# A hybrid attention and mixture-of-experts layer: first weight block loaded in two halves with the second rows of x between them, and transposes of later rows inside running products

## The chip, the core and the metric

The kernel runs on one core of one Trainium2 chip. The time is the device time of one execution in microseconds (us). A core has TensorE (PE, with its weight loads PEld), VectorE (DVE), ScalarE (ACT), GpSimd (POOL) and SyncE (SP), which here only issues transfers. All data are float32. In the trace one float32 product or transpose leaves two records, so "x16" on PE is eight instructions.

## The reference, cut to what matters

256 tokens of width 1024, with 16 meta tokens in front (272 rows), go through one layer. First a mixer: one input projection feeds forgetting attention and sparse latent attention side by side; both are gated, merged and projected. Then a mixture of 32 experts, of which each token uses 4. At the end an RMS norm.

```python
h = concatenate([meta_tokens, x])
xn = rms_norm(h, norm_mix_g)
proj = xn @ w_in                   # 1024 x 4076: qa ka va fa cq ckv kr kidx iw ga gb
o_a = fox_attention(qa, ka, va, cumsum(log_sigmoid(fa + b_forget)))
o_b = dsa_attention(latent queries and keys from cq, ckv, kr, kidx, iw)   # top 64 keys
merged = sigmoid(ga) * (o_a @ w_branch_a) + sigmoid(gb) * (o_b @ w_branch_b)
h = h + merged @ w_out
h = h + moe(rms_norm(h))           # per expert: x @ w_gate_up, clamped SwiGLU, @ w_down
out = rms_norm(h)[16:]
```

The part that the change touches is the start of `xn @ w_in`: the narrow columns fa, cq, ckv, kr, kidx and iw, 492 of them, called mid.

## The kernel before, in words

The 272 rows are three tiles: tile 0 and tile 1 are the first and second 128 rows of x, tile 2 the 16 meta rows. For each tile t, `input_rows(t)` on TensorE transposes the scaled rows, 128 features (a chunk) at a time, into two banks of four chunks each, named `("xT", t, 0)` and `("xT", t, 1)`; VectorE copies each bank to `xnT`, multiplied by the norm's gain (L855). Ahead of that, ScalarE squares and sums the rows (L632), takes the root (L634), and VectorE scales them (L870 to L874). Then `mid_block(t, s)` multiplies the 8 chunks of tile t with weight block s, one half of mid's columns (246 columns each; 8 products of 128x246). Blocks 0 and 1 lie in slots 0 and 1 of a ring of weight slots.

The order on TensorE is the order in which the code is written: rows 0, block 0 on tile 0, rows 1, block 0 on tile 1, rows 2, block 1 on tiles 0 and 1, then the meta rows (`meta_strips`, L1360) and the wide columns (`feature_major`, L1379). A TensorE instruction that waits holds up all those behind it. SyncE issues the transfers in the order written (L446 to L467), all on one queue: first rows of x, the identity, block 0, second rows of x, meta rows, block 1, and then the next blocks. GpSimd waits for block 1 (L599) before it issues its own loads, so that they don't compete with the first ones.

Banks of PSUM go round in six (`ROT`) by the list of jobs (`mixer_jobs`). `fill_begin` waits until a bank is empty, `wait_emptied(pe, name)` waits until a bank's contents have been copied out, `loaded(s)` waits for slot s. The change touches the load of block 0 (L448), the load of the second rows of x (L449) and `mid_block` with its callers (L1329 to L1350). After the mixer, the experts' weights stream through four wide slots in the same memory; a slot is refilled as soon as the products that read it are done.

Of the kernel before, what the change touches and what calls it, by code (L numbers as in the profile page):

```python
# [24 lines left out]
CH = D // P  # L25
# [18 lines left out]
C_QA, C_KA, C_VA, C_MID = 0, 512, 1024, 1536  # L44
MID = 8 + QRANK + KVRANK + ROPE + ID + IH
# [91 lines left out]
def build(nc, x, meta, w_in, b_forget, w_uq, w_uk, w_uv, w_qidx, kln_g, kln_b, w_a, w_b, w_out,  # L137
# [10 lines left out]
    with ctx:  # L148
# [3 lines left out]
        def sem(name):  # L152
            return ctx.enter_context(nc.semaphore(name))
# [128 lines left out]


        s_x = [sem(f"x_tile{t}_loaded") for t in range(3)]
        s_vec = sem("feature_vectors_loaded")
        s_vec2 = sem("latent_vectors_loaded")
        s_idn = sem("identity_loaded")
# [8 lines left out]
        slot_loaded = [sem(f"slot{n}_loaded") for n in range(NSLOT)]  # L296
# [83 lines left out]
        def job_bank(name):  # L380
            return bank[JOB[name] % ROT]

        def fill_begin(pe, name):

            n = JOB[name]
            if n >= ROT:
                pe.wait_ge(emptied[n % ROT], n // ROT)

        def fill_end(last, name):
            last.then_inc(filled[JOB[name] % ROT], 1)  # L390
# [7 lines left out]
        def wait_emptied(eng, name):  # L398
            eng.wait_ge(emptied[JOB[name] % ROT], JOB[name] // ROT + 1)
# [14 lines left out]
        def slot(n):  # L414

            return ring[:, (n % NSLOT) * SLOT:(n % NSLOT + 1) * SLOT]
# [7 lines left out]
        w_in_v = w_in[0].rearrange("(c p) n -> p c n", p=P)  # L424

        def load(sp, n, dst, src):

            if n >= NSLOT:
                wait_filled(sp, LAST_READ[n - NSLOT])
            sp.dma_start(dst, src).then_inc(slot_loaded[n % NSLOT], 16)  # L430

        def in_cols(sp, n, col, width):
            load(sp, n, slot(n)[:, 0:CH * width].rearrange("p (c n) -> p c n", c=CH),
                 w_in_v[:, :, col:col + width])
# [10 lines left out]
        def _(sp):  # L445
            sp.dma_start(h1[:, 0:D], x[0, 0:P, :]).then_inc(s_x[0], 16)  # L446
            sp.dma_start(kst[:, 0:P], consts[:, 0:P]).then_inc(s_idn, 16)
            in_cols(sp, 0, C_MID, MID // 2)  # L448
            sp.dma_start(h1[:, D:2 * D], x[0, P:2 * P, :]).then_inc(s_x[1], 16)  # L449
            sp.dma_start(xs[0:META, 2 * D:3 * D], meta).then_inc(s_x[2], 16)  # L450
            in_cols(sp, 1, C_MID + MID // 2, MID // 2)
            for k in range(2):
# [169 lines left out]
        def _(sc):  # L622
# [6 lines left out]
            for t, (rows, _) in enumerate(TILES):  # L629
                sc.wait_ge(s_x[t], 16)  # L630
                src = h1[:, t * D:(t + 1) * D] if t < 2 else xs[0:META, 2 * D:3 * D]
                sc.activation(qtok[0:rows, 0, :], src, ACT.Square, accum_out=st[0:rows, t:t + 1]).then_inc(s_ss, 1)  # L632
                sc.wait_ge(s_ms, t + 1)
                sc.activation(st[:, 3 + t:4 + t], st[:, 3 + t:4 + t], ACT.Sqrt).then_inc(s_sd, 1)  # L634
# [208 lines left out]
        def _(dve):  # L843
# [155 lines left out]
            for i in range(len(ITEMS) + 2):  # L999
# [21 lines left out]
                if i >= 2:  # L1021
                    k = i - 2
                    _, t, h = ITEMS[k]
                    pair = k // 4
                    if pair >= 2:

                        dve.wait_ge(s_pv, pair - 1)
                    wait_filled(dve, ("PT", k))
                    src = job_bank(("PT", k))
                    dst = pT[2 * (pair % 2) + h % 2]  # L1030
                    v.tensor_copy(dst[0:META, 384 + t * P:384 + (t + 1) * P], src[0:META, 256:384])
                    empty_end(v.tensor_copy(dst[:, t * P:t * P + (t + 1) * P], src[:, 0:(t + 1) * P]), ("PT", k))
# [255 lines left out]
        def _(pe):  # L1288
            mm = nc.tensor.matmul
            tr = nc.tensor.transpose  # L1290
            def loaded(n):

                pe.wait_ge(slot_loaded[n % NSLOT], 16 * (n // NSLOT + 1))
# [4 lines left out]
            def win(n, width=256):  # L1298
                return slot(n)[:, 0:CH * width].rearrange("p (c n) -> p c n", c=CH)
# [14 lines left out]
            def input_rows(t):  # L1314

                rows = TILES[t][0]
                pe.wait_ge(s_xs, t + 1)
                for n in range(2 if t < 2 else 1):
                    name = ("xT", t, n)
                    fill_begin(pe, name)  # L1320
                    for c in range(4 if t < 2 else CH):
                        ins = tr(job_bank(name)[:, c * rows:(c + 1) * rows],
                                 xs[0:rows, t * D + (4 * n + c) * P:t * D + (4 * n + c + 1) * P],
                                 ident[0:rows, 0:rows])
                    fill_end(ins, name)

            half = MID // 2

            def mid_block(t, s):  # L1329

                rows, col = TILES[t]
                name = ("mid", t)
                if s == 0:
                    for n in range(2):
                        wait_emptied(pe, ("xT", t, n))
                    fill_begin(pe, name)
                loaded(s)
                for c in range(CH):
                    ins = mm(job_bank(name)[:, s * half:(s + 1) * half], xnT[:, c, col:col + rows],
                             win(s, half)[:, c, :], start=c == 0, stop=c == CH - 1)  # L1340
                if s == 1:
                    fill_end(ins, name)

            input_rows(0)
            mid_block(0, 0)
            input_rows(1)
            mid_block(1, 0)
            input_rows(2)
            mid_block(0, 1)
            mid_block(1, 1)  # L1350

# [16 lines left out]
            n = V_ROWS - V_Q  # L1368
# [579 lines left out]
```

## Time and profile before

| | |
|---|---|
| median of 3 runs | 1167.86 us (1166.9 to 1169.16) |
| the profiled execution: its own time | 1166.38 us |
| its span | 1164.6 us |
| mean granted TensorE clock | 0.987 |
| TensorE busy | 1103.6 us (95%) |
| VectorE, ScalarE, GpSimd busy | 332.2, 203.7, 14.2 us |
| bytes moved | 433.66 MB, mean 372 GB/s |

The busy share is a mean over stages with different limits; a stage has to be looked at by itself. In a line of a timeline, the first number is the start and the second the length in us; the number in square brackets is how long the engine had been idle before it and what ended that. The time from a transfer's issue to its landing is measured from the start of the issuing instruction.

### The profile page before, as it was taken

How to read it: one execution, taken by the hardware profiler on the slowest of the kernel's cores; microseconds unless marked ns; L12 is line 12 of the kernel's file. 1: busy time of each engine (PE TensorE's matmuls, PEld its weight loads, DVE VectorE, ACT ScalarE, POOL GpSimd, SP SyncE). 2: the span in 40 equal slices, each digit the busy share in tenths (PEclk: the TensorE clock that was granted, in tenths of full speed). 3: DMA queues.
4: the chain of work that ended last, by engine and by line, in shares of the span. 5: the costliest groups of instructions: out<-in, count | busy, mean ns of one | idle time of the engine just before them, and what ended most of it. 6: DMA issues, size and time to landing. Idle time of an engine off the chain costs nothing. (4 is left out here: it accounts for less than half of the span.)

```text
span 1164.6 us, 13608 instructions
## 1 busy us (share of the span) xinstructions
PE 1103.6 (95%) x5490; PEld 528.7 (45%) x5490; DVE 332.2 (29%) x774; ACT 203.7 (17%) x359; POOL 14.2 (1%) x27
## 2 busy tenths in 40 slices
PE   8999999999999999898989998989898989899997
PEld 6878888554343434343434343334333434343433
DVE  2256442231333131313131313131313131313223
ACT  2437772031101010101010101010101010101012
POOL 3010000000000000000000000000000000000000
PEclk9999999999999999999989999999999999999999
DMA  9813336959999999999999999999999999999994
GB/s 309 277 37 110 108 110 272 377 209 422 421 431 430 432 432 432 431 432 432 432 432 431 431 431 431 431 432 431 432 432 432 431 432 432 432 431 432 425 427 170
DMA packets 39734, 433.66 MB, mean 372 GB/s; under 512 B 3144, under 2 KB 19682, under 8 KB 23188
## 3 DMA queue, kind: packets, MB, share of 16 engines
q1 hardware_dynamic: 38144, 429.45, 88.1%
q0 software_dynamic: 960, 2.30, 0.6%
q10 hardware_dynamic: 596, 1.45, 0.4%
q8 instruction: 23, 0.38, 0.1%
q14 instruction: 11, 0.09, 0.0%
HBM read 432.13 MB, written 1.05 MB: 372 GB/s over the span
## 5 line engine op out<-in xcount | busy, mean ns | idle before, releaser
L1730 PE MATMUL psum<-arena 128*64 128x512 f32 x1016 | 229.4, 606 | 11.5 <-DMA arena<-in_w_gate_up 11.5
L1730 PE MATMUL psum<-ring,arena 128*64 128x512 f32 x968 | 218.5, 606 | 10.1 <-DMA ring<-in_w_gate_up 10.1
L1730 PEld LDWEIGHTS psum<-arena 128*64 128x64 f32 x1016 | 72.2, 139 | 161.1 <-issue 143.0
L1730 PEld LDWEIGHTS psum<-ring,arena 128*64 128x64 f32 x968 | 68.6, 139 | 152.7 <-issue 148.9
L1746 PE MATMUL psum<-ring,arena 128*64 128x512 f32 x544 | 120.5, 595 | 10.8 <-DMA ring<-in_w_down 8.5
L1192 DVE TENSOR_TENSOR arena<-psum,biasT 128x512 f32<-128x512 f32 x64 | 44.3, 692 | 295.4 <-PE psum L1702 291.0
L855 DVE TENSOR_TENSOR arena<-psum,vT 128x512 f32<-128x512 f32 (+1 forms) x42 | 28.5, 681 | 338.0 <-PE psum L1629 327.3
L1746 PE MATMUL psum<-arena 128*64 128x512 f32 x480 | 106.3, 595 | 10.7 <-DMA arena<-in_w_down 10.7
L769 ACT ACTIVATE arena<-psum 128x1024 f32<-128x1024 f32 x32 | 32.8, 1024 | 333.3 <-PE psum L1730 319.9
L1216 DVE TENSOR_TENSOR h<-h,psum 128x1024 f32<-128x1024 f32 x64 | 75.3, 1218 | 16.0 <-PE psum L1771 14.0
L1746 PEld LDWEIGHTS psum<-ring,arena 128*64 128x64 f32 x544 | 41.9, 137 | 77.9 <-issue 77.9
L1746 PEld LDWEIGHTS psum<-arena 128*64 128x64 f32 x480 | 35.8, 137 | 71.2 <-issue 65.6
L776 ACT ACTIVATE arena<-arena 128x512 f32<-128x512 f32 x32 | 20.2, 630 | 266.1 <-DVE arena L1200 266.1
L1771 PE MATMUL psum<-kst,wr 64*128 64x512 f32 x256 | 63.6, 615 | 1.6 <-ACT kst L786 1.6
L1629 PEld LDWEIGHTS psum<-arena 128*128 128x128 f32 x512 | 58.4, 192 | 12.9 <-issue 12.9
L1629 PE MATMUL psum<-arena 128*128 128x128 f32 x512 | 61.4, 278 | 0.0
L1579 PE MATMUL psum<-arena,ring 128*128 128x256 f32 x256 | 60.5, 379 | 0.0
L786 ACT ACTIVATE kst<-psum 128x512 f32<-128x512 f32 x32 | 19.1, 597 | 216.7 <-PE psum L1746 216.7
L1579 PEld LDWEIGHTS psum<-arena,ring 128*128 128x128 f32 x256 | 46.2, 190 | 5.7
L1702 PEld LDWEIGHTS psum<-kst,arena 128*128 128x128 f32 x256 | 27.4, 141 | 25.4 <-issue 24.3
L1702 PE MATMUL psum<-kst,arena 128*128 128x128 f32 x256 | 35.0, 280 | 0.8 <-ACT arena L769 0.8
L1771 PEld LDWEIGHTS psum<-kst,wr 64*128 64x128 f32 x256 | 22.2, 186 | 22.6 <-issue 20.8
(233 smaller groups left out, 762.8 us busy)
## 6 DMA issues: line engine op xcount, KB each, us to landing
arena<-in_w_gate_up SPq DMA_DIRECT2D x28, 4096.0 KB, 30.9
ring<-in_w_gate_up SPq DMA_DIRECT2D x27, 4096.0 KB, 31.2
arena<-in_w_down SPq DMA_DIRECT2D x14, 4096.0 KB, 30.0
ring<-in_w_down SPq DMA_DIRECT2D x12, 4096.0 KB, 30.0
ring<-in_w_in SPq DMA_DIRECT2D x14, 1024.0 KB, 11.9
arena<-in_w_gate_up SPq DMA_DIRECT2D x13, 1024.0 KB, 14.9
arena<-in_w_gate_up SPq DMA_DIRECT2D x5, 2048.0 KB, 24.9
ring<-in_w_down SPq DMA_DIRECT2D x10, 1024.0 KB, 15.8
```

The source lines that it names most:

```text
L769: sc.activation(gl.rearrange("q (b j p) -> q b j p", p=P, j=DN_ROWS), banks(home, home + 2).rearrange("q (b p j) -> q b j p", p=P, j=DN_ROWS),
L776: sc.activation(sg, glu, ACT.Sigmoid, scale=1.702).then_inc(s_sig, 1)
L786: sc.activation(yr, bank[1], ACT.Copy).then_inc(s_y, 1)
L855: return v.tensor_tensor(dst, src, vec.unsqueeze(2).broadcast_to([P] + cols), ALU.mult)
L1192: return v.tensor_tensor(dst.rearrange("p (m j) -> p m j", m=8), src, bias[:, m:m + 8, cols(e, 1)].broadcast_to([P, 8, CAP]), ALU.add)
L1216: v.tensor_tensor(half, half, banks(4 + 2 * t, 6 + 2 * t), ALU.add).then_inc(s_acc[t], 1)
L1579: ins = mm(job_bank(name)[:, 0:SEQ], win(8 + m // 2)[:, c, (m % 2) * P:(m % 2 + 1) * P], xnT[:, c, META:KEYS], start=c == 0, stop=c == CH - 1)
L1629: ins = mm(bank[k][:, c * P:(c + 1) * P], hs[:, t, (4 * k + c) * P:(4 * k + c + 1) * P], pick[:, t, :], start=t == 0, stop=t == 1)
L1702: ins = tr(bank[home + m // 4][:, (m % 4) * P:(m % 4 + 1) * P], gl[:, m * P:(m + 1) * P], ident)
L1730: ins = mm(bank[home + n][h * CAP:(h + 1) * CAP, :], xg[:, c, e * CAP:(e + 1) * CAP], w[:, h * D + n * 512:h * D + (n + 1) * 512], start=c ...
L1746: ins = mm(bank[1][n * CAP:(n + 1) * CAP, :], act[:, c * CAP:(c + 1) * CAP], w[:, n * 512:(n + 1) * 512], start=first, stop=last)
L1771: ins = mm(bank[4 + 2 * t + n], pickgT[n * CAP:(n + 1) * CAP, t * P:(t + 1) * P], yr[n * CAP:(n + 1) * CAP, :], start=True, stop=True)
```

## The change

Block 0 is loaded by two transfers, chunks 0 to 3 and chunks 4 to 7, with the second rows of x between them; the first half counts on a semaphore of its own. `mid_block` gets a range of chunks, so that a block on a tile can be computed in two pieces. The transposes of tile 1 stand behind the fifth chunk of block 0 on tile 0, those of the meta rows behind the sixth chunk of block 0 on tile 1. The wait for the slot stands ahead of chunk 4, and the waits for the copies of a tile's two banks stand ahead of chunk 0 and chunk 4.

```diff
+        s_first = sem("first_half_of_first_weights_loaded")
...
-            in_cols(sp, 0, C_MID, MID // 2)
+            first = slot(0)[:, 0:CH * (MID // 2)].rearrange("p (c n) -> p c n", c=CH)
+            half = CH // 2
+            sp.dma_start(first[:, 0:half, :], w_in_v[:, 0:half, C_MID:C_MID + MID // 2]).then_inc(s_first, 16)
             sp.dma_start(h1[:, D:2 * D], x[0, P:2 * P, :]).then_inc(s_x[1], 16)
+            sp.dma_start(first[:, half:CH, :], w_in_v[:, half:CH, C_MID:C_MID + MID // 2]).then_inc(slot_loaded[0], 16)
             sp.dma_start(xs[0:META, 2 * D:3 * D], meta).then_inc(s_x[2], 16)
...
-            def mid_block(t, s):
+            def mid_block(t, s, c0=0, c1=CH):
 
                 rows, col = TILES[t]
                 name = ("mid", t)
-                if s == 0:
-                    for n in range(2):
-                        wait_emptied(pe, ("xT", t, n))
+                if s == 0 and c0 == 0:
                     fill_begin(pe, name)
-                loaded(s)
-                for c in range(CH):
+                    pe.wait_ge(s_first, 16)
+                for c in range(c0, c1):
+                    if c == CH // 2 or s == 1:
+                        loaded(s)
+                    if s == 0 and c % 4 == 0:
+                        wait_emptied(pe, ("xT", t, c // 4))
                     ins = mm(job_bank(name)[:, s * half:(s + 1) * half], xnT[:, c, col:col + rows],
                              win(s, half)[:, c, :], start=c == 0, stop=c == CH - 1)
-                if s == 1:
+                if s == 1 and c1 == CH:
                     fill_end(ins, name)
 
             input_rows(0)
-            mid_block(0, 0)
+            mid_block(0, 0, 0, 5)
             input_rows(1)
-            mid_block(1, 0)
+            mid_block(0, 0, 5, CH)
+            mid_block(1, 0, 0, 6)
             input_rows(2)
+            mid_block(1, 0, 6, CH)
             mid_block(0, 1)
             mid_block(1, 1)
```

On TensorE, from the transposes of tile 0 to the first products with block 1, before. 128x128 rows are transposes of x (eight to a tile), 128x16 those of the meta rows, 128x246 are products of `mid_block`:

```order
L1322 MATMUL psum<-kst,arena 128x128 x7
L1339 MATMUL psum<-ring,arena 128x246 [waits slot0_loaded,bank2_emptied,bank1_emptied]
L1339 MATMUL psum<-ring,arena 128x246 x7
L1322 MATMUL psum<-kst,arena 128x128 [waits x_scaled]
L1322 MATMUL psum<-kst,arena 128x128 x7
L1339 MATMUL psum<-ring,arena 128x246 [waits bank0_emptied,slot0_loaded,bank5_emptied,bank4_emptied]
L1339 MATMUL psum<-ring,arena 128x246 x7
L1322 MATMUL psum<-kst,arena 128x16 [waits bank1_emptied,x_scaled]
L1322 MATMUL psum<-kst,arena 128x16 x7
L1339 MATMUL psum<-ring,arena 128x246 [waits slot1_loaded]
```

and the same place now, where line numbers are those of the changed kernel:

```order
L1326 MATMUL psum<-kst,arena 128x128 x7
L1345 MATMUL psum<-ring,arena 128x246 [waits bank1_emptied,first_half_of_first_weights_loaded]
L1345 MATMUL psum<-ring,arena 128x246 x3
L1345 MATMUL psum<-ring,arena 128x246 [waits bank2_emptied,slot0_loaded]
L1326 MATMUL psum<-kst,arena 128x128 [waits x_scaled]
L1326 MATMUL psum<-kst,arena 128x128 x7
L1345 MATMUL psum<-ring,arena 128x246 x3
L1345 MATMUL psum<-ring,arena 128x246 [waits bank4_emptied,first_half_of_first_weights_loaded,bank0_emptied]
L1345 MATMUL psum<-ring,arena 128x246 x3
L1345 MATMUL psum<-ring,arena 128x246 [waits bank5_emptied,slot0_loaded]
L1345 MATMUL psum<-ring,arena 128x246
L1326 MATMUL psum<-kst,arena 128x16 [waits bank1_emptied,x_scaled]
```

The first product now waits for one bank and half a block, the fifth for the other bank and the other half. The transposes of the second rows moved ahead of three products, those of the meta rows ahead of two.

On SyncE's queue at the start of the kernel, before:

```order
L446 DMA h<-in_x 128x1024
L447 DMA kst<-consts 128x128
L430 DMA ring<-in_w_in 128x8x246
L449 DMA h<-in_x 128x1024
L450 DMA arena<-in_meta_tokens 16x1024
```

and now:

```order
L447 DMA h<-in_x 128x1024
L448 DMA kst<-consts 128x128
L451 DMA ring<-in_w_in 128x4x246
L452 DMA h<-in_x 128x1024
L453 DMA ring<-in_w_in 128x4x246
L454 DMA arena<-in_meta_tokens 16x1024
```

The second rows of x stand behind half of block 0 instead of the whole of it, and the queue is one instruction longer.

## Rows read from the trace of the kernel before

**Rows 1.** The page's chain that ended last, by engine.
```profile
PE 29%; DMA 18%; ACT 0%; issue 0%; DVE 0%; SPq 0%; ACTq 0%; DVEq 0%
```

**Rows 2.** Stages: length, busy of PE, PEld, DVE, ACT, POOL; clock, DMA share, GB/s.
```profile
5.00:16.00 11.00, 7.40 (x40) 5.47 (x39) 4.93 (x13) 3.12 (x8) 1.46 (x3) 1.00 1.06 336
...
29.00:60.00 31.00, 31.00 (x150) 26.16 (x150) 8.12 (x37) 14.53 (x38) 0.00 (x0) 1.00 0.84 262
60.00:100.00 40.00, 39.39 (x242) 28.97 (x241) 26.28 (x95) 18.33 (x45) 3.89 (x8) 1.00 0.26 79
100.00:186.00 86.00, 86.00 (x488) 70.03 (x486) 39.66 (x184) 63.47 (x110) 0.00 (x0) 1.00 0.29 99
186.00:253.00 67.00, 65.31 (x278) 44.46 (x276) 19.13 (x53) 12.17 (x15) 0.00 (x0) 1.00 0.77 312
253.00:430.00 177.00, 176.77 (x886) 70.14 (x884) 47.40 (x83) 18.69 (x28) 0.00 (x0) 1.00 1.00 423
430.00:1156.00 726.00, 677.93 (x3269) 267.46 (x3266) 181.42 (x303) 66.02 (x106) 0.00 (x0) 0.98 0.99 424
```

**Rows 3.** Timeline of SyncE's queue, 0 to 3 us: start, length, instruction.
```profile
1.20 0.41 SPq L447 DMA_DIRECT2D kst<-consts  x1
1.66 0.43 SPq L430 DMA_DIRECT2D ring<-in_w_in  x1
2.13 0.58 SPq L449 DMA_DIRECT2D h<-in_x  x1
2.75 0.78 SPq L450 DMA_DIRECT2D arena<-in_meta_tokens  x1
```

**Rows 4.** Transfers issued in 1 to 3.4 us: KB each, us to landing.
```profile
ring<-in_w_in SPq DMA_DIRECT2D x1, 984.0 KB, 8.1
...
kst<-consts SPq DMA_DIRECT2D x1, 64.0 KB, 3.4
...
h<-in_x SPq DMA_DIRECT2D x1, 512.0 KB, 9.2
...
arena<-in_meta_tokens SPq DMA_DIRECT2D x1, 64.0 KB, 8.8
```

**Rows 5.** Timeline of all engines, 4 to 21 us.
```profile
7.07 1.09 PE L1322 MATMUL psum<-kst,arena 128*128 128x128 f32 x8 [0.42 <-DVE arena L874]
7.83 1.29 DVE L855 TENSOR_TENSOR arena<-psum,vT 128x512 f32<-128x512 f32 x2 [0.67 <-PE psum L1322]
...
9.91 3.56 PE L1339 MATMUL psum<-ring,arena 128*128 128x246 f32 x16 [1.75 <-DMA ring<-in_w_in]
11.32 1.06 ACT L632 ACTIVATE arena<-h 128x1024 f32<-128x1024 f32 x1 [5.29 <-DMA h<-in_x]
...
13.93 1.09 PE L1322 MATMUL psum<-kst,arena 128*128 128x128 f32 x8 [0.46 <-DVE arena L874]
14.54 0.58 POOL L601 DMA_DIRECT2D bfor<-in_b_forget  x1 [12.04 <-DMA ring<-in_w_in]
14.62 1.29 DVE L855 TENSOR_TENSOR arena<-psum,vT 128x512 f32<-128x512 f32 x2 [0.75 <-PE psum L1322]
...
16.02 3.56 PE L1339 MATMUL psum<-ring,arena 128*128 128x246 f32 x16 [0.99 <-DVE arena L855]
...
16.44 0.79 DVE L874 TENSOR_SCALAR arena<-arena,st 16x1024 f32<-16x1024 f32 x1
...
20.10 6.92 PE L1339 MATMUL psum<-ring,arena 128*128 128x246 f32 x32
```

**Rows 6.** The fifth weight block: issue, time to landing, and its first use.
```profile
L430 SPq DMA_DIRECT2D ring<-in_w_in x1: 3273/3273/3273, 11.2 to 11.2; - x1
...
DMA to landing us min/median/max: 19.9/19.9/19.9
...
44.59 7.61 PE L1379 MATMUL psum<-arena,ring 128*128 128x256 f32 x34
```

## The prediction

> **What bounds the kernel now.** I read the chain of waits first, then the stages, then the front of the kernel instruction by instruction. The chain [rows 1] is made of TensorE and of DMA alone. The table by stage [rows 2] says where each of them limits. From 430 us to 1156 us the DMA share is 0.99 at 424 GB/s and TensorE has gaps: the weights of the experts set the pace there. From 29 us to 430 us TensorE is busy in nearly all of every stretch (31.00 of 31.00, 39.39 of 40, 86.00 of 86, 65.31 of 67, 176.77 of 177), so what ends earlier at 29 us can make all of this start earlier, and with it the freeing of the slots into which the experts are loaded. The change lies in the stretch from 5 us to 16 us, the one of the front where TensorE has holes: 7.40 busy of 11.00.
>
> The holes are in the front's timeline [rows 5], in square brackets. The transposes of the first 128 rows of x run from 7.07 to 8.16 us. The first projection starts at 9.91, 1.75 us later, and what it waited for is the load of the first weight block. It ends at 13.47; 0.46 us are lost until the second rows of x are scaled. Their transposes run from 13.93 to 15.02; 0.99 us are lost until VectorE has copied them out. Together 1.75 + 0.46 + 0.99 = 3.20 us, and no edit at this place can give more than that. From 8.16 us to 20.10 us, where the products with the second weight block begin, are 11.94 us, so the work in between is 11.94 - 3.20 = 8.74 us.
>
> **The landings.** Start on the queue [rows 3] plus time to landing [rows 4]: constants 1.20 + 3.4 = 4.60 us; first weight block (984 KB) 1.66 + 8.1 = 9.76; second rows of x (512 KB) 2.13 + 9.2 = 11.33; meta rows 2.75 + 8.8 = 11.55. GpSimd, which waits for the second weight block, wakes at 14.54 [rows 5]. One queue, in order: the second rows of x took 11.33 - 9.76 = 1.57 us behind the first block. The first block itself took 9.76 - 4.60 = 5.16 us, and the second block of the same size at most 14.54 - 11.55 = 2.99 us. So 2.17 us of the first block are a slow start that its size doesn't explain, and I can't see in which of its halves they lie.
>
> **The change, part by part.**
> Loads. The same bytes in a new order: half a block (492 KB), second rows of x, the other half, meta rows. One more instruction stands on SyncE's queue, 0.43 us by the row of the first block [rows 3]; it costs nothing, since the queue is ahead of the data: the second rows of x are issued at 2.13 and land at 11.33. Second rows of x: if the slow start lies in the first half, the second half that is taken from ahead of them is worth 2.99 / 2 = 1.50 us, and they land at 11.33 - 1.50 = 9.83; if it is spread evenly, they gain 5.16 / 2 = 2.58 us and land at 8.75. First half: between 9.83 - 1.57 = 8.26 and 8.75 - 1.57 = 7.18. Second half: the same bytes as before ahead of it and in it, so 11.33 us. Second weight block, and the loads of GpSimd behind it: unchanged.
>
> First projection, chunks 0 to 3. They need the first half (8.26 at the latest) and now only the first copy of VectorE. Two copies take 1.29 us from 7.83, so the first is done at about 8.5 and, with 0.11 us as between 15.91 (14.62 + 1.29) and 16.02, TensorE starts at 8.6. Eight products took 3.56 us, so one is 0.445 and four end at 10.4. This hole is 0.45 us where it was 1.75.
>
> Chunk 4. It waits for the second half: 11.33 plus the 0.15 us that lay between landing (9.76) and start (9.91) is 11.48. A new hole of 1.08 us. Behind this waiting product stand, in order, the transposes of the second rows, the rest of the first projection, and all later work of TensorE. It ends at 11.93.
>
> Transposes of the second rows. From landing (11.33) to transposes (13.93) passed 2.60 us: square and root on ScalarE, scaling on VectorE. With 8.75 to 9.83 they could start at 11.35 to 12.43, but not ahead of chunk 4. So they start between 11.93 and 12.43. I take 12.2, a hole of 0.27 us, because a slow start has some of its weight at the beginning.
>
> The rest. Behind the start of the transposes is 8.74 - 5 x 0.445 = 6.52 us of work. The copies that the second projection needs: they ended 15.91 - 13.93 = 1.98 us after the transposes began, while TensorE asks for the first after 1.09 + 3 x 0.445 = 2.4 us. So the hole of 0.99 us goes, covered by the last three products; without them it would be back. The transposes of the meta rows are asked for 5.1 us after 12.2, at 17.3; their scaling stood at 16.44 to 17.23 behind those copies [rows 5], 3.3 us behind the start of the transposes at the latest, now 15.5. No wait there. The products with the second weight block then start at 12.2 + 6.52 = 18.7 us instead of 20.10. Their weights are there at 14.54 at the latest.
>
> Transposes inside running products: the changes between the two kinds of instruction are as many as before or a few more, at no cost that a row shows. Meta rows' transposes stand directly between products already, with no hole behind them (16.02 + 3.56 = 19.58, then 20.10 with eight transposes between).
>
> Sum: 3.20 - (0.45 + 1.08 + 0.27) = 1.4 us less. By the bounds of the start of the transposes (11.93 and 12.43) it is 1.65 and 1.15. Cost outside: none found, since from 29 us on no weight block is near its deadline. The fifth block is issued at 11.2 us and lands 19.9 us later, at 31.1; TensorE asks for it at 44.59 [rows 6]. So what is late next is work of TensorE alone, and the 1.4 us pass through: the expert loads, which start when attention and the output projection have freed room, start 1.4 us earlier, and from 186 us to 253 us the DMA share is 0.77, so they have room to.
>
> The Trainium skill speaks against one part. "DMA: Bandwidth & Descriptors" (Anatomy of one DMA — SWDGE (gpsimd) path) gives each transfer a fixed cost of about 2.0 us, most of it the confirmation of the last write. Were that cost paid in series, an estimate from that page would put the second half at 13.3 us and the sum at about 0.4 us slower. This trace disagrees with a cost in series: the meta rows land 0.22 us behind the second rows of x.
>
> **The rivals.**
> A, nothing arrives. Something between 29 us and the end takes back the 1.4 us. For it: the holes left in 60 to 100 us and in 186 to 253 us (2.3 us in all), and a weight-bound expert stage. Against it: TensorE's own results feed the chains of the other engines there, so they shift with it. Time: 1167.9.
> B, a slow start is paid by every weight transfer that comes up behind another kind of data. Place: the landing of the second half, with chunk 4 and everything on TensorE behind it. Then each half costs 1.50 + 2.17: the first lands at 4.60 + 3.67 = 8.27, the second rows of x at 9.84, the second half at 13.51, chunk 4 ends at 14.1, and the second block's products start at 20.6: 0.5 us slower, 1168.4. It decides from a landing of 13.0 us on (20.10 - 6.52 - 0.60). For it: the first block's 5.16 us. Against it: the second weight block came behind x rows as well and took 2.99 at most.
> C, the clock. In the trace the granted clock is 1.00 (2.4 GHz) from 5 us to 16 us, holes included [rows 2]. If the new mixture of holes and transposes lets it fall to 1.2 GHz after chunk 4, the 11 products left take 11 x 0.445 = 4.9 us more: 1171.4, slower by 3.5. For it: a hole of 1.08 us behind only four products. Against it: the stretch before had a hole of 1.75 us and kept the clock. "TensorE: Matmul & The Clock Gate" (Part 4: PE-mode transpose) says that transposes don't count as activity in the same way as products; by it the 2.55 us from 13.47 to 16.02, which held only transposes and holes, were the most dangerous, and the trace has 1.00 there; after the change such a stretch is shorter.
> D, the expert stage answers to its start. The mean granted clock is 0.98 from 430 us on [rows 2], so it falls there at times while TensorE waits for weights; where it falls moves with the start. That can add to the 1.4 us or take more than it. I price it by the 2.3 us by which the three runs before differ at one and the same start: 1164.2 or 1168.8.
>
> **How the numbers follow.** The chances: forecast 0.64, A 0.15, B 0.08, C 0.03, D 0.10 (half on each side). The sum is made against the profiled execution, whose span is 1164.6 us and whose own time is 1166.38; it becomes 1165.0. That execution is 1.5 us under the median of the runs shown, 1167.86 (1166.9 to 1169.16). Against the median the forecast is 1167.86 - 1.4 = 1166.5. The three runs before spread over 2.3 us, so a median of a few runs is itself uncertain by about 1 us; the range is 1165.0 to 1168.7, which holds the forecast, A and B. A measurement of this kernel can tell about 0.2%, 2.3 us, from no change. Neither the forecast nor A nor B passes that bound. Faster by more: 0.12 (D's better side, and scatter on top of the 1.4 us). Slower by more: 0.05 (C, and scatter on top of B or of D's worse side). Within it: 0.83.
>
> **What would show it.** In the profile after: the first projection starts at about 8.6 us and waits for VectorE's copy, not for a load; a hole of about 1.1 us stands before its fifth product, put down to the weights; ScalarE's square of the second rows starts at 8.8 to 9.8 us; no wait for the copy before the second projection; the products with the second block start at 18.5 to 18.9; the meta products, the gate_up products of the first expert (250.95 before) and the end are earlier by the same amount. I am wrong if the second half lands well behind 11.5 us, if the second rows of x are no earlier than 10.5, if the clock shows under 1.00 before 29 us, or if the lead at 20 us is no longer there at 253 us.

## The result, and the profile after

The changed kernel takes 1164.55 us (median of 12 runs, 1163.12 to 1165.75) against 1167.73 us for the kernel before (12 runs, 1166.90 to 1169.32): a ratio of 0.9973, 95% interval 0.9965 to 0.9981. It is faster by 3.2 us (2.2 to 4.1), where 1.4 us and a time of 1166.5 (1165.0 to 1168.7) were forecast.

The two profiled executions differ by less: 1165.41 us of its own time after, 1166.38 before. The difference at the front is between the two. The queue of SyncE and the landings of its transfers after, columns as in [rows 3] and [rows 4]:

```profile
2.13 0.51 SPq L452 DMA_DIRECT2D h<-in_x  x1
2.68 0.43 SPq L453 DMA_DIRECT2D ring<-in_w_in  x1
```
```profile
ring<-in_w_in SPq DMA_DIRECT2D x1, 492.0 KB, 8.3
...
h<-in_x SPq DMA_DIRECT2D x1, 512.0 KB, 7.3
```

The second rows of x land at 2.13 + 7.3 = 9.43 us, 1.9 us earlier than before [rows 3, 4]; the second half of block 0 lands at 2.68 + 8.3 = 10.98. Timeline of the changed kernel over the same stretch as [rows 5]:

```profile
6.89 1.09 PE L1326 MATMUL psum<-kst,arena 128*128 128x128 f32 x8 [0.19 <-DVE arena L878]
7.66 1.29 DVE L859 TENSOR_TENSOR arena<-psum,vT 128x512 f32<-128x512 f32 x2 [0.67 <-PE psum L1326]
...
8.49 1.90 PE L1345 MATMUL psum<-ring,arena 128*128 128x246 f32 x8 [0.51 <-DVE arena L859]
9.49 1.06 ACT L636 ACTIVATE arena<-h 128x1024 f32<-128x1024 f32 x1 [3.64 <-DMA h<-in_x]
...
11.01 0.68 PE L1345 MATMUL psum<-ring,arena 128*128 128x246 f32 x2 [0.62 <-DMA ring<-in_w_in]
...
12.11 1.09 PE L1326 MATMUL psum<-kst,arena 128*128 128x128 f32 x8 [0.41 <-DVE arena L878]
...
12.80 1.29 DVE L859 TENSOR_TENSOR arena<-psum,vT 128x512 f32<-128x512 f32 x2 [0.75 <-PE psum L1326]
...
13.04 3.91 PE L1345 MATMUL psum<-ring,arena 128*128 128x246 f32 x18
...
16.88 0.66 PE L1326 MATMUL psum<-kst,arena 16*128 16x16 f32 x8
...
17.47 7.75 PE L1345 MATMUL psum<-ring,arena 128*128 128x246 f32 x36
```

Four products run as soon as VectorE's first copy is there (8.49); the fifth (11.01) waits 0.62 us for the second half; the transposes of the second rows wait 0.41 us for the scaling; then nothing waits any more. The holes are 0.51 + 0.62 + 0.41 = 1.54 us where they were 3.20 [rows 5]. The last line holds two products with block 0 and sixteen with block 1; those sixteen took 6.92 us before, so they start at 17.47 + 7.75 - 6.92 = 18.3 instead of 20.10: a lead of 1.8 us. It is the lead of the second rows of x. ScalarE begins their square 1.83 us earlier (9.49 instead of 11.32), their transposes start 1.82 us earlier (12.11 instead of 13.93), and from there to the products with block 1 pass 6.2 us in both kernels: the hole of 0.99 us is gone, and three more products stand in its place.

The stages, columns as in [rows 2], and the first products of the first expert (250.95 us before):

```profile
5.00:16.00 11.00, 9.27 (x49) 7.01 (x48) 5.90 (x15) 3.26 (x9) 1.64 (x3) 1.00 1.07 337
...
186.00:253.00 67.00, 65.30 (x277) 43.70 (x277) 19.15 (x53) 10.74 (x14) 0.00 (x0) 1.00 0.76 308
253.00:430.00 177.00, 175.78 (x880) 69.78 (x878) 47.88 (x85) 18.69 (x28) 0.00 (x0) 1.00 1.01 425
430.00:1156.00 726.00, 675.93 (x3274) 265.65 (x3271) 181.88 (x301) 67.01 (x107) 0.00 (x0) 0.98 0.99 423
```
```profile
249.16 4.08 PE L1738 MATMUL psum<-arena 128*64 128x512 f32 x18
```

The lead is still 1.79 us at 249 us. The stages between are as busy as before, and the chain that ended last has the same shares as in [rows 1], TensorE 29% and DMA 18%. So the front does what was described, and the lead goes through the mixer whole. From the first expert's products to the end of the span pass 914.4 us after (1163.6 - 249.16) and 913.7 before (1164.6 - 250.95), which is why these two executions differ by only 1.0 us. What is to be explained is that the two medians differ by 3.2 us. In the experiments P is the theory that the lead passes to the end one to one and nothing else happens; Q, that the change itself brings the 3.2 us; R came up on the way and is told below: that some executions lose the clock for 3 to 4 us near 250 us, and that this adds to the lead.

### The profile page after: what moved, and what is told of

Its sections match the earlier page's. It is cut to its first block and busy times, and to the rows that moved or that the text cites. A ratio compares the mean times of both kernels' runs of the same rounds, so it can differ in the third digit from the quotient of the medians.

```text
span 1163.6 us, 13610 instructions
## 1 busy us (share of the span) xinstructions
PE 1101.5 (95%) x5490; PEld 526.2 (45%) x5490; DVE 332.2 (29%) x774; ACT 203.7 (18%) x359; POOL 14.2 (1%) x27
## 3 DMA queue, kind: packets, MB, share of 16 engines
HBM read 432.13 MB, written 1.05 MB: 372 GB/s over the span
```

## The experiments

Each was timed in alternation with the kernel before on one chip. Lines with the same time before are from the same chip; there were five chips.

| kernel | median us | before, us | ratio (95% interval) |
|---|---|---|---|
| again | 1164.94 | 1166.38 | 0.9987 (0.9978 to 0.9996) |
| loads_only | 1165.33 | 1166.38 | 0.9989 (0.9980 to 0.9998) |
| order_only | 1166.37 | 1166.38 | 1.0001 (0.9992 to 1.0010) |
| fill4 | 1165.71 | 1166.38 | 0.9997 (0.9988 to 1.0006) |
| again2 | 1164.43 | 1166.08 | 0.9988 (0.9979 to 0.9997) |
| before_again | 1165.83 | 1166.08 | 0.9997 (0.9988 to 1.0006) |
| before_fill4 | 1168.02 | 1166.08 | 1.0024 (1.0013 to 1.0034) |
| fill16 | 1171.78 | 1166.08 | 1.0052 (1.0038 to 1.0065) |
| again3 | 1164.20 | 1167.46 | 0.9976 (0.9967 to 0.9985) |
| before_again2 | 1167.19 | 1167.46 | 1.0001 (0.9992 to 1.0010) |
| again4 | 1164.38 | 1167.08 | 0.9977 (0.9968 to 0.9986) |
| keep_after | 1164.70 | 1167.08 | 0.9977 (0.9967 to 0.9987) |
| keep_before | 1165.86 | 1167.08 | 0.9992 (0.9983 to 1.0001) |
| keep_heavy | 1166.45 | 1167.08 | 0.9994 (0.9985 to 1.0003) |
| again5 | 1164.85 | 1167.00 | 0.9982 (0.9973 to 0.9991) |
| before_again3 | 1166.77 | 1167.00 | 0.9995 (0.9987 to 1.0004) |
| keep_before2 | 1167.41 | 1167.00 | 1.0004 (0.9994 to 1.0013) |
| keep_after2 | 1164.61 | 1167.00 | 0.9974 (0.9963 to 0.9985) |

**The change once more (again, again2, again3, again4, again5).** No edit.

> The changed kernel once more, unchanged in what it does. Theory P (the lead at the front passes through one to one): TensorE starts the products with the second weight block about 1.8 us earlier than the kernel before, and the time is 1.8 us less (ratio 0.9985); the 3.2 us measured first were that lead and scatter. Theory Q (the expert stage turns its earlier start into more): the lead at 249 us is 1.8 us again, but the time is about 3.2 us less (ratio 0.9973).

> The changed kernel a third time, on whatever chip this call gets. The first comparison gave a ratio of 0.9973, the second 0.9987. P (pass-through of a lead of 1.8 us): 0.9985. Q (more than the lead): 0.9975 or less. A ratio near 0.9985 twice in three would put the first one down to scatter between sessions.

> The changed kernel once more, in a third session. P (the lead of the front and nothing else): ratio 0.9985 (0.9987 and 0.9988 in the two sessions behind the first one). If the first ratio of 0.9973 was the change's own effect, one of the sessions should show it again.

> The changed kernel beside the kernel before, in a fifth comparison. So far the ratio was 0.9973, 0.9987, 0.9988 and 0.9976. Theory R: in some executions the granted clock falls for 3.4 us near 248 us, in the router's stage, where TensorE and not the weights set the pace, which costs up to 1.7 us; how often each kernel meets that fall differs between comparisons and adds to the front's lead of 1.8 us. Theory Q: the change itself gives 3.2 us. R: a ratio between 0.9973 and 0.9990, with the kernel before alone moving between comparisons (1166 or 1167.6).

> The changed kernel in a sixth comparison; the unmodified pair beside the pair with extra products. R: between 1.4 and 3.2 us under the kernel before (mean of the five so far: 2.3).

With the first comparison there are six: 3.2, 1.4, 1.7, 3.3, 2.7 and 2.2 us between the medians, 2.4 on average. The changed kernel keeps its level, 1164.2 to 1164.9; the kernel before moves from 1166.1 to 1167.7. So 3.2 was the high end. The six differences scatter by 0.8 us around their average, which by that scatter is uncertain by about 0.8 us itself (an estimate from these six numbers). P's 1.8 us (0.9985) lies inside five of the six intervals; that of the first comparison ends at 0.9981, short of it. Q's 3.2 us (0.9973) lies outside two, those of again and again2. Neither alone explains all six.

The landings at the front move by up to 1.5 us between executions of one kernel. In again2 the second rows are there by 8.22 us and nothing waits for weights at all:

```profile
8.22 1.06 ACT L636 ACTIVATE arena<-h 128x1024 f32<-128x1024 f32 x1 [2.10 <-DMA h<-in_x]
8.76 2.32 PE L1345 MATMUL psum<-ring,arena 128*128 128x246 f32 x10 [0.51 <-DVE arena L859]
```

One pair of profiles is therefore one draw of the lead, and ten profiles of the two unedited kernels give a better one. The products with block 1 start at 19.64 to 20.10 us in the four of the kernel before (mean 19.88) and at 17.05 to 18.57 in the six of the changed kernel (mean 18.00): a lead of 1.9 us. The last piece of the output projection in the first profile of the kernel before:

```profile
239.47 1.88 PE L1598 MATMUL psum<-ring,arena 128*128 128x512 f32 x4
```

That is 239.47 - 20.10 = 219.4 us behind the first product with block 1, and 219.4 us it is in every one of the ten, so the mixer hands on each execution's lead to within 0.03 us. The rest is as long in both: from the first expert's products to the end of the span pass 914.15 us on average in the eight profiles with the front as before or with order_only's, and 914.12 in the twelve with the split load, with single values from 912.7 to 915.9; by their scatter the two means can be told apart from about 0.8 us on (an estimate). The expert stage varies by 3 us between executions, but not with the change. That speaks against Q, whose surplus of 1.3 us and more would have to lie there.

**One part alone (loads_only, order_only).**

```diff
-            mid_block(0, 0, 0, 5)
+            mid_block(0, 0)
             input_rows(1)
-            mid_block(0, 0, 5, CH)
-            mid_block(1, 0, 0, 6)
+            mid_block(1, 0)
             input_rows(2)
-            mid_block(1, 0, 6, CH)
```

> Block 0 in two halves with the second rows of x between them, but all eight products of a tile together, as before: the transposes stand behind whole products again. Worked out from the trace after (second half there at 11.0, transposes possible at 12.1): the first product at 8.5 us, the fifth at 11.0, the eighth ends at 12.8, transposes 12.8 to 13.9, a hole of 0.99 us for VectorE's copies, second projection from 14.9, products with block 1 from 19.0 us: a lead of 1.1 us. P: time 1.1 us less than before. Q: more than 1.1 us less, about 2.

order_only has the order of TensorE as changed, and block 0 in one transfer ahead of the second rows of x, as before.

> Block 0 in one transfer as before, with the transposes inside the running products as in the changed kernel. The second rows of x land at 11.3 us as before, so their transposes can start at 13.9; only five products stand ahead of them (9.9 to 12.1), so the hole there grows from 0.46 to 1.8 us while the hole of 0.99 us behind them goes. Products with block 1 from 20.4 us: 0.3 us later than before. P: time 0.3 us more. Q: 0 to 1 us more. If the order of TensorE brought most of the gain by itself, the time would be 1 us or more below before.

loads_only is 1.05 us under the kernel before on its chip (again: 1.44), order_only at 0.0, where P expected 0.3 over it. TensorE in order_only:

```profile
9.61 2.35 PE L1341 MATMUL psum<-ring,arena 128*128 128x246 f32 x10 [1.36 <-DMA ring<-in_w_in]
13.74 1.09 PE L1322 MATMUL psum<-kst,arena 128*128 128x128 f32 x8 [1.78 <-DVE arena L874]
14.67 3.91 PE L1341 MATMUL psum<-ring,arena 128*128 128x246 f32 x18
```

The hole of 0.99 us behind the transposes is gone, and one of 1.78 us stands ahead of them: the second rows come no earlier, and there are only five products to wait with. The order alone moves the hole. It is the new order of the loads that brings the rows earlier. TensorE in loads_only:

```profile
8.70 3.64 PE L1345 MATMUL psum<-ring,arena 128*128 128x246 f32 x16 [0.51 <-DVE arena L859]
12.18 1.03 PE L1326 MATMUL psum<-kst,arena 128*128 128x128 f32 x8
13.66 3.56 PE L1345 MATMUL psum<-ring,arena 128*128 128x246 f32 x16 [0.44 <-DVE arena L859]
...
17.74 6.92 PE L1345 MATMUL psum<-ring,arena 128*128 128x246 f32 x32
```

The products with block 1 start at 17.74, where 19.0 was expected. Two things account for it. The second half came early enough in this execution that the fifth product hardly waited (3.64 us for eight products, 3.56 without a wait). And the hole behind the transposes is 0.44 us, not 0.99: this kernel keeps the changed `mid_block`, which waits for the first copy alone ahead of its first product, and I had overlooked that. The second rows of x came early too (8.60), so this one front says little of the usual gain. By the medians the loads with the split waits bring 1.1 us of the gain and the order of TensorE 0.4; the intervals overlap.

**The lead taken back and the slope (fill4, fill16, before_fill4).** Extra products of 246 columns that nothing needs:

```diff
+            for _ in range(4):
+                mm(bank[7][:, 0:half], mid[:, 2, 0:P], mid[:, 2, 0:half], start=True, stop=True)
             mid_block(0, 1)
```

> The changed kernel with four extra products of 246 columns into an unused bank, ahead of the first products with block 1: 4 x 0.445 = 1.8 us of TensorE work that nothing needs. It takes back the lead at the front exactly. P: the time of the kernel before (ratio 1.000, within 0.0005). Q: also near 1.000 if Q's surplus comes from the start of the expert stage; if the surplus has another source, the time stays 1.3 us below before (0.9989).

> The changed kernel with 16 extra products (7.1 us of TensorE work) ahead of the first products with block 1. P: its time is 7.1 us above the changed kernel and 5.3 above the kernel before (ratio 1.0046): a slope of one between what the front loses and the time. Q: the slope is larger (1.8 times: 12.7 us above the changed kernel, ratio about 1.0078), or, if the expert stage can absorb, smaller.

> The kernel before with four extra products (1.8 us) at the same place. P: 1.8 us slower than before (ratio 1.0015). Q: about 3.2 us slower (1.0027).

Sixteen of them took 6.64 us, by the lines of fill16:

```profile
18.22 6.80 PE L1358 MATMUL psum<-arena 128*128 128x246 f32 x32
24.86 2.45 PE L1345 MATMUL psum<-ring,arena 128*128 128x246 f32 x11
```

Its time is 7.35 us over the changed kernel on the same chip: a slope of 1.1, with an uncertainty of 1 to 2 us in 7. Q's slope (12.7 us) is out. Four products (1.7 us) cost the changed kernel 0.8 us by the medians and the kernel before 1.9: on both sides of 1.7 and not to be told from it. What TensorE loses at the front passes to the end about one to one, and together with the equal expert stages of the profiles this rules Q out.

**A null (before_again, before_again2, before_again3).** The kernel before against itself.

> The kernel before against itself: a null. Every theory expects 1.000; how far it is off shows how much of a ratio is no change at all. Its profile gives a second draw of the landings at the front and of the length of the expert stage (913.7 us from its first products to the end in the profile before); I expect the length of the expert stage to differ by up to 1.5 us between two profiles of the same kernel.

> The kernel before once more, a null beside again3: ratio 1.000. Its level is what is asked: it was 1167.7 us in the first comparison and 1166.4 and 1166.1 in the next two, while the changed kernel stayed at 1164.4 to 1164.9. If the level is near 1166.2 again, the first session's kernel before was the odd one. In the profile, the clock between 245 and 256 us may be 1.00 throughout or fall to about 0.6 for some 3 us, as it did in 4 of 10 profiles so far.

> The kernel before against itself once more: ratio 1.000. If R is right, its times fall into two groups some 1.5 us apart, near 1165.8 and 1167.6, and how many are in the upper one decides its median.

All three ratios hold 1.000. So no null goes against its interval, and the move of the changed kernel's ratio between 0.9973 and 0.9988 asks for something more than the scatter inside one comparison. The split into two groups of times that R expected of before_again3 is hinted at (six from 1164.9 to 1166.8, five from 1167.7 to 1168.7), but eleven times don't show it.

before_again's profile also had something that the first one hadn't: the granted clock falls near 250 us. It is plainest between two executions of the changed kernel, from the last piece of the output projection to the first expert's products. That piece in the profile after (the expert's products are shown above, at 249.16), then both in again3:

```profile
237.66 1.88 PE L1606 MATMUL psum<-ring,arena 128*128 128x512 f32 x4
```
```profile
237.93 1.88 PE L1606 MATMUL psum<-ring,arena 128*128 128x512 f32 x4
250.02 12.31 PE L1738 MATMUL psum<-arena 128*64 128x512 f32 x52
```

11.50 us after, 12.09 in again3. No wait is longer. The stretch from 248 to 252 us, first after, then again3 (the granted clock is the number behind GpSimd's):

```profile
248.00:252.00 4.00, 3.99 (x22) 2.06 (x24) 2.14 (x7) 1.28 (x1) 0.00 (x0) 1.00 0.33 103
```
```profile
248.00:252.00 4.00, 3.75 (x14) 2.30 (x16) 2.14 (x7) 1.28 (x1) 0.00 (x0) 0.57 0.41 118
```

In again3 TensorE was at 1.2 GHz for part of it, behind a router stage of short products and holes of 0.2 to 0.7 us. The first refill of a slot, which waits for the first expert's products, is issued at 251.14 and at 252.93, so 1.98 and 2.91 us behind their start: another 0.9 us. Together 1.5 us, ahead of a stage in which TensorE has no gaps until 430 us [rows 2]. This is theory R: some executions have such a fall, and how many of each kernel's do shifts its median.

Of the 15 profiles without extra products in the router's stage (both kernels' first ones among them), 8 have such a fall between 245 and 259 us: 3 of 6 with the front as before, or with order_only's or before_fill4's, and 5 of 9 with the split load. From the last piece of the output projection to the first expert's products pass 11.48 to 11.50 us in each of the seven without it and 11.93 to 12.26 in the eight with it. The expert stage behind it is 1.2 us longer on average where there was a fall (914.8 against 913.7 in all others). The own times of the unedited kernels go the same way. The changed kernel's profiled executions took 1165.41, 1164.60 and 1163.42 us without the fall (mean 1164.5) and 1164.47, 1167.02 and 1167.13 with it (1166.2). The kernel before took 1166.38 and 1165.74 without (1166.1), 1166.68 and 1168.68 with (1167.7). A fall costs 1.6 to 1.7 us in either; and like against like, the change is worth 1.6 us without the fall and 1.5 with it. These are two and three executions each, and 1164.47 with a fall lies under 1164.60 without, so the sizes are rough; they are nearer to P's 1.8 than to 3.2.

**The router's holes filled (keep_after, keep_before, keep_heavy, keep_after2, keep_before2).**

```diff
+            def keep_busy(n):
+                for _ in range(n):
+                    mm(bank[5][:, 256:512], ident, kst[:, 0:256], start=True, stop=True)
...
+            keep_busy(1)
             pe.wait_ge(s_mask, 2)
...
+            keep_busy(2)
             pe.wait_ge(s_pick0, 2)
...
+            keep_busy(1)
             n_pass = pe.value_load(npi[0:1, 0:1], min_val=1, max_val=SEQ // CAP)
```

> The changed kernel with four extra products of 256 columns in the holes of the router's stage (1, 2 and 1, ahead of the three waits between 244 and 250 us). R, if they keep the clock up: no value under 1.00 in the profile between 242 and 256 us, a time 0 to 0.8 us under the changed kernel's and less scatter. If the clock falls in spite of them: as much scatter, and 0.3 to 1.0 us more.

> The kernel before with the same four extra products. R, if the clock is kept: this kernel is 1.8 us above keep_after, the front's lead and no more, even if the pair without the extra products differs by 3 us on the same chip. Q: the pair differs by 3 us with them as well.

> The changed kernel with ten extra products (3, 4 and 3), which fill more than the holes: about 4.3 us of work against 1.4 us of holes, so 2.5 to 3 us more time than the changed kernel if nothing else changes. R expects the clock at 1.00 throughout 242 to 256 us, and the smallest scatter of the four.

> The kernel before with the four extra products in the holes of the router's stage, repeated. It was 0.7 us (means) and 1.2 us (medians) under the kernel before. R: it is again at 1165.9 to 1166.2 whatever the kernel before does, hence 0 to 1.5 us under it. If the first result was scatter: equal to the kernel before or above it.

> The changed kernel with the same extra products, repeated. R: 1.7 us under the kernel before with them (1.65 the first time), the front's lead; equal to the changed kernel within 0.4 us. Q: 3 us under.

In the profiles of these five the clock is 1.00 from 240 to 258 us each time. With a fall in 8 of 15 otherwise, five without one may still be luck (about 1 in 20 for such a split). keep_heavy costs 2.1 us over again4, for ten products, where 2.5 to 3 were expected. Stage 248 to 252 us in keep_before2, the same columns:

```profile
248.00:252.00 4.00, 4.00 (x27) 3.29 (x26) 1.83 (x8) 3.03 (x5) 0.00 (x0) 1.00 0.98 315
```

The times don't follow. keep_before is 1.2 us under the kernel before on its chip, as R wanted, but keep_before2 is 0.4 over it on the next; keep_after and keep_after2 are level with again4 and again5 (0.3 over, 0.2 under). The pairs with filled holes differ by 1.2 and 2.8 us where the plain pairs differ by 2.7 and 2.2. So R, as the explanation of what is beyond the lead, failed its repetition. The fall is real and costs what was shown; that the kernel before meets it more often than the changed one is not shown, and the profiles (3 of 6, 5 of 9) speak against it.

The profile of keep_before2 has something else. Its front is that of the kernel before:

```profile
9.99 5.25 PE L1339 MATMUL psum<-ring,arena 128*128 128x246 f32 x16 [1.63 <-DMA ring<-in_w_in]
15.07 1.03 PE L1322 MATMUL psum<-kst,arena 128*128 128x128 f32 x8
...
21.19 5.05 PE L1339 MATMUL psum<-ring,arena 128*128 128x246 f32 x23
```
```profile
8.00:11.00 3.00, 1.37 (x7) 1.05 (x6) 1.29 (x2) 0.00 (x0) 0.00 (x0) 0.87 1.06 336
11.00:14.00 3.00, 3.00 (x9) 2.46 (x9) 1.07 (x3) 2.39 (x5) 0.00 (x0) 0.56 1.10 348
```

Behind the hole of 1.63 us the granted clock is 0.87 and then 0.56, and the first projection takes 5.25 us instead of 3.56 [rows 5]. The products with block 1 start at 21.19 instead of 20.10. So a fall can come in the front as well, behind the hole that the change takes away, and it costs 1.1 us there. It is in 1 of the 8 profiles whose first projection waits as before (or, like order_only, for a whole block), and in none of the 12 with the split load. One in eight at 1.1 us is 0.14 us on average; to make up 0.5 us it would have to come in nearly half of the executions. One profile can't say how often it does.

## Why the prediction was right or wrong

**Right, by the profile after.** The order of the events was the one described: the first product waits for the copy and not for a load (8.49, forecast 8.6); chunk 4 waits for the second half; the square of the second rows starts at 9.49 (forecast 8.8 to 9.8); no wait for the copies ahead of the second projection; no wait for a weight block from there to 249 us; and the lead unchanged at 249 us. Case C did not come: the granted clock was 1.00 from 4 to 30 us in all twelve profiles with the split load. Rival A (nothing arrives) is out: the changed kernel was faster in all six comparisons. Rival B is out: the second half landed at 10.98, not 13.51. A fixed cost of 2 us in series, by which the second half would have come at 13.3, did not show either: it landed 1.55 us behind the second rows of x for its 492 KB, as those had taken 1.57 us for 512 KB before. The section of the Trainium skill that the prediction cites for that cost is about transfers that GpSimd issues; these are SyncE's.

**Wrong: the size of the sum.** The sum gave 1.4 us; the lead was 1.8 in the profile after and 1.9 on average over ten. The term that failed is the 6.52 us of work behind the start of the transposes. They started at 12.11 (12.2 forecast), and the products with block 1 at 18.3: 6.2 us. The prediction got the 6.52 by taking 5 x 0.445 = 2.2 us from the work, but the five products ahead of the transposes, each group of which ends in a wait, took 1.90 + 0.68 = 2.6, and those left behind stand in a row at 0.43 each (nine in 3.84 us, from 13.04 to 16.88). That is 0.3 of the missing 0.4 us, the start of the transposes 0.1.

In the prediction's list of holes the miss stands elsewhere: the hole ahead of chunk 4 was 0.62 us and not 1.08, because the second half landed at 10.98 instead of 11.33. That hole alone decides little. Had the half come at 11.33, chunk 4 would have ended at about 12.16 (11.33 + 0.15 + 0.68), and the transposes waited until 12.11 for the scaled rows anyway. The other holes held within 0.15 us (0.51 for 0.45, 0.41 for 0.27). I also took single landings as constants. In the profiles since, ScalarE starts on the second rows of x at 10.86, 10.94, 11.28 and, in before_fill4, 9.89 us with the front as before (11.32 in the first), and at 8.22 to 9.77 in the changed kernel.

**Wrong: the range, and the chance of "faster".** 1164.55 is 0.45 us below the range, and a gain of more than 2.3 us had a chance of 0.12. The larger part of the miss, the 1.3 us between the lead and 3.2, is no term of the sum: no stage of the profiles holds it on average. The later comparisons gave 1.4 to 3.3, and what moves between them is the level of the kernel before, 1166.1 to 1167.7. The prediction could not know this; why it moves is open. Case D looked for a surplus in the expert stage. That stage does vary by up to 3 us, but not with the start (914.15 us before, 914.12 with the split load). The falls whose cost was measured lie ahead of it, in the router's stage (8 of 15 profiles, 1.6 us) and, once, in the front. The kernel before had neither in the one profile I read, and its own time was 1.5 us under the median of its runs; that gap was stated and not followed up. Two of its three later profiles have the router's fall.

**Wrong: an argument in C.** "The stretch before had a hole of 1.75 us and kept the clock" was read from one execution. keep_before2 shows the same hole, 1.63 us, with the clock lost behind it. C named the fall as a danger that the change might bring. In these runs it was seen only in the front that the change removes.

**Still open.** Six comparisons average 2.4 us between medians, uncertain by about 0.8; the lead explains 1.8 to 1.9, and like against like the profiles give 1.5 to 1.6. Whether the other 0.5 us is more than the scatter between comparisons is not shown. Nor is it settled why the kernel before stands at 1166.1 to 1166.4 in two comparisons and at 1167.0 to 1167.7 in four while the changed kernel stays within 0.7 us. The fall behind the front's hole is one candidate, since only the kernel before had it; that it is the cause is argued, not shown. To show it, the first hole of the kernel before would have to be filled with extra products as the router's were. It wasn't tried.

## What to carry to other kernels

Split the first weight block where the data of the next step can slip in between, and look at both things it sets free: by the medians the load order brought the larger part here (1.1 of 1.4 us), and the instruction order alone brought nothing that could be measured. In this kernel a microsecond at the front is a microsecond at the end (slope 1.1 by 16 extra products, and a mixer of 219.4 us in every execution), although weights set the pace of the last stage. Cut the time into stretches between fixed events and compare each over several profiles: here the mixer hardly varied, and the landings, the router's stage and the expert stage did. One profile is one draw: where its own time is off the median of the runs by as much as the effect looked for, take several profiles before pricing a hole, a landing or the clock.

## What the runs showed of the hardware

The granted clock falls to 1.2 GHz in some executions and not in others of the same kernel, behind a stretch of short products and holes: in 8 of 15 profiles near 250 us, with 0.6 us lost ahead of the first expert and 0.9 in its first products in again3, and once at the front, where eight products took 5.25 us instead of 3.56. "TensorE: Matmul & The Clock Gate" (HAM oscillation — how this bites in real kernels) of the Trainium skill describes a kernel whose waits for data cost it the clock again and again; the trace agrees that gaps go ahead of the fall, and here it comes in one execution and not in the next. Landings move as well: GpSimd, which waits for the second weight block, woke at 13.57 us in one execution of the changed kernel and at 14.98 in another. Between the landings and the router hardly anything moves: from the first product with block 1 to the last piece of the output projection pass 219.35 to 219.37 us in ten executions of two kernels.
